# Last output projection, its norm and the first up-projections by token halves, small transfers repacked and partly on ScalarE's queue, a reordered first slot, in a two-layer hybrid decoder on eight cores

## What was changed

- The last output projection (slot 7) is computed in two halves of 256 tokens: `oa` for the first half, then `ob` for the second. A statistics matmul is fed by squares of two channel chunks at a time. `hst`, `hn` and `hm` are the norm, the addition of x, the second norm and the next input of each half. The first three up-projections of slot 8 (`ua`) start on the first half; `up` completes them.
- The loads of `xin` for that addition (`ol`) stand among the attention items, and the store that ends the feed-forward norm before it (`n1:D3`) stands after `ga:2`.
- The constants, the sample rows and the state of layer 0 are loaded on ScalarE's queue at the start; the bias tiles are loaded on that queue too, each behind the exponentials of the wave before the last that used its buffer. The table of biases is loaded by an item of its own, `bl`.
- `XRs`, `xcs`, `mms`, `rrs` and `iis` have time ahead of channel, so that the state moves as one run per partition; the value cache has a second copy with the key position first, laid out by the host.
- The order of the items of slot 0 is new.

```diff
...
-        "i1:S0 n2:S xrh:0 i1:S1 i1:S2 i1:S3 stat:S2 consts xr:0 conv:0 xr:1 xrh:1 xr:2 xrh:2 il:0 xr:3 cast:0 gate:0 cast:1 conv:1 il:1 xr:4 kvk:0 "
...
-        "ate:7 gl:4 att:5 ato:3 ats:8 ate:8 gl:5 att:6 ato:4 ato:5 att:7 gl:6 ato:6 att:8 gl:7 ato:7 ato:8 ga:0 ga:1 ga:2 ga:3 ga:4 ga:5 ga:6 ga:7 "
-        "stat:I2 out:0 out:1 out:2 cache:5 out:3 out:4 n2:I out:5 out:6 out:7"
+        "xrh:0 i1:S0 i1:S1 i1:S2 n2:S bl i1:S3 stat:S2 xr:0 consts xr:1 xr:2 conv:0 il:0 xr:3 conv:1 xrh:1 cast:0 xr:4 gate:0 cast:1 xr:5 gate:1 "
+        "xrh:2 negb lexpa:0 lscan:0 xr:6 il:1 il:2 lexpm:0 kvk:0 lexpa:1 kvv conv:2 xrh:3 cache:0 bias2 kvk:1 xr:7 lexpm:1 gag:0 q:0 cast:2 gate:2 "
...
+        "ate:7 gw sc:2 sc:3 att:5 att:6 ato:4 ate:8 i1:I3 gl:5 gl:6 att:7 ato:5 ato:6 att:8 gl:7 ato:7 ato:8 ga:0 ga:1 ga:2 ga:3 ga:4 ga:5 ga:6 "
+        "ga:7 stat:I2 out:0 out:1 out:2 out:3 out:4 n2:I out:5 cache:5 out:6 out:7"
...
-        "xr:0 up:9 up:10 kvh up:11 xr:1 up:12 up:13 up:14 up:15 up:16 up:17 up:18 xrh:0 up:19 xr:2 up:20 cache:15 xr:3 up:21 up:22 up:23 up:24 up:25 up:26 "
...
-        "att:7 gl:7 ato:7 ga:0 ga:1 ga:2 ga:3 ga:4 ga:5 ga:6 ga:7 n1:D3 out:0 out:1 out:2 out:3 out:4 out:5 out:6 out:7"
...
+        "att:1 ats:5 gl:1 ate:4 att:2 ato:0 n1:D0 att:3 ato:1 ol:0 ats:6 ato:2 gl:2 ate:5 ate:6 att:4 gl:3 n1:D1 ato:3 att:5 ol:1 ato:4 n1:D2 "
+        "att:6 ats:7 ol:2 ato:5 ate:7 gl:4 gl:5 ato:6 gl:6 att:7 gl:7 ato:7 ga:0 ga:1 ga:2 n1:D3 ga:3 ga:4 ol:3 ga:5 ga:6 ga:7 oa:0 oa:1 oa:2 oa:3 "
+        "ob:0 hst:0 ob:1 hn:0 ob:2 hn:1 ob:3 hn:2"
...
     (
...
+        "down:2 down:3 down:4 down:5 down:6 down:7 stat:D1 n1:D0 n1:D1 n1:D2 n1:D3"
...
+    if kind in ("oa", "ob"):
+        return [("wout", m[1], i)]
...
     st_h = din("st_h", [DEPTH, 128, NCH * NB])
-    st_c = din("st_c", [DEPTH, 128, NCH, 3 * NB])
...
+    cvk = din("cvk", [DEPTH, 128, NB, 256])
...

-    XRs = mk("XRs", [128, NCH, 7, NB], F32, RS)
...
+                if (s, ("ua", j)) in work:
+                    fill("W", ("u", s, j, vg), lambda k: wt[:, k, c:c + 128], lambda k: hf[:, k, half(1)], NCH, lambda t: t[:, half(1)],
+                         hneed(("O", s)), t=banks.of("u", s, j, vg))
+                    banks.give("W", "u", s, j, vg)
+                    continue
                 fill("W", ("u", s, j, vg), lambda k: wt[:, k, c:c + 128], lambda k: hf[:, k, :], NCH, lambda t: t[:, :], hneed(("O", s)))
                 if p == 0:
...
+        def half_stat(ph, pr, hv):
+            key = ("st", "O", 8, ph, hv)
+            if pr == 0:
+                t, free = banks.take("W" if hv else "N", *key, hold=bool(hv))
+                pe.wait_ge(free)
+            t = banks.of(*key)
+            pe.wait_ge(sq_ok.at("O", 8, ph, pr, hv))
+            for cc in range(2):
+                r = e.matmul(t[:, 0:256], ones_b[:], sq[sq_no["O", 8, ph, pr, hv] % 3][:, half(cc)], start=(pr == 0 and cc == 0), stop=(pr == 3 and cc == 1))
+            r.then_inc(sq_used.tick("O", 8, ph, pr, hv), 1)
+            if pr == 3 and hv:
+                banks.give("W", *key)
+
+        def out_half(s, pr, hv):
+            p, l = mixer_of(s)
+            wt = wtile(s, "wout", l, pr)
+            pe.wait_ge(w_here(s, "wout", l, pr))
+            t, free = banks.take("W", "m", s, pr, hv)
+            pe.wait_ge(free)
+            for cc in range(2):
+                fill("W", ("m", s, pr, hv), lambda k: wt[:, k, cc * 128:cc * 128 + 128], lambda k: merged[:, k, half(hv)], NCH,
+                     lambda t: t[:, half(cc)], lambda k: (merge_ok.at(s, k),), inc=(cc == 1), t=t)
+            if pr:
+                half_stat(1, pr - 1, hv)
...
+        def hst(s, v):
+            half_stat(v // 2 + 1, 3, v % 2)
+
+        def hn(s, v):
+            if v % 4:
+                half_stat(2, v % 4 - 1, v // 4)
+
+        def ua(s, j):
+            p, l = ffn_of(s)
+            hf, c = h[p % 2], (j % 2) * 128
+            for vg in range(2):
+                wt = wtile(s, "wup", l, vg * 16 + j // 2)
+                pe.wait_ge(w_here(s, "wup", l, vg * 16 + j // 2))
+                t, free = banks.take("W", "u", s, j, vg, hold=True)
+                pe.wait_ge(free)
+                fill("W", ("u", s, j, vg), lambda k: wt[:, k, c:c + 128], lambda k: hf[:, k, half(0)], NCH, lambda t: t[:, half(0)],
+                     lambda k: (h_ok.at("O", s, k, 0),), inc=False, t=t)
+
         do = {"i1": i1, "nst": nst, "n1": n1, "kvk": kvk, "kvv": kvv, "q": q, "xr": xr, "up": up, "usc": usc, "down": down, "gate": gate, "ls1": ls1,
-              "ats": ats, "att": att, "ato": ato, "gag": gag, "gl": gl, "ga": ga, "out": out}
+              "ats": ats, "att": att, "ato": ato, "gag": gag, "gl": gl, "ga": ga, "out": out, "oa": oa, "ob": ob, "hst": hst, "hn": hn, "ua": ua}
...
+        def half_square(ph, pr, hv, out, src):
+            n = sq_no["O", 8, ph, pr, hv]
+            act.wait_ge(sq_used.at(*sq_at[n - 3]))
+            e.activation(out=out(sq[n % 3]), in_=src, func=AF.Square).then_inc(sq_ok.tick("O", 8, ph, pr, hv), 1)
+
+        def out_half(s, pr, hv):
+            t = full("m", s, pr, hv)
+            half_square(1, pr, hv, lambda q: q[:], t[:, :])
+
+        def oa(s, pr):
+            if pr == 3:
+                tables(LNS)
+            out_half(s, pr, 0)
+
+        def ob(s, pr):
+            out_half(s, pr, 1)
+
+        def hst(s, v):
+            ph, hv = v // 2 + 1, v % 2
+            eps = cst[:, 1:2] if ph == 1 else cst[:, 0:1]
+            tables(LNS)
+            act.wait_ge(sq_used.at("O", 8, ph, 3, hv))
+            act.wait_ge(x_ok.at("D", 7, 7) if ph == 1 else x_ok.at(*(("O", 8, 7) if hv else ("O", 8, 7, 0))))
+            t = banks.of("st", "O", 8, ph, hv)
+            e.activation(out=rstd[:, half(hv)], in_=t[:, 0:256], func=AF.Ln, scale=1.0 / D, bias=eps).then_inc(banks.done("st", "O", 8, ph, hv), 1)
+            act.wait_ge(banks.emptied("st", "O", 8, ph, hv))
+            e.activation(out=rstd[:, half(hv)], in_=rstd[:, half(hv)], func=AF.Exp, scale=-0.5).then_inc(rstd_ok.tick("O", 8, ph, hv), 1)
+
+        def hn(s, v):
+            c2, hv = v % 4, v // 4
+            act.wait_ge(x_ok.at(*(("O", 8, 2 * c2 + 1) if hv else ("O", 8, 2 * c2 + 1, 0))))
+            half_square(2, c2, hv, lambda q: q[:].rearrange("p (c n) -> p c n", n=256), mbuf[:, 2 * c2:2 * c2 + 2, half(hv)])
...
             r.then_inc(exp_ok.tick(n), 1)
+            s2, w2 = (s, w + 2) if w < 6 else (s + 1, w - 6)
+            if w < 8 and s2 < 8:
+                e.dma_start(out=biasp[w2 % 2][:], in_=nbias[:, w2, :]).then_inc(bp_in[w2 % 2].tick(s2, w2), 16)

...
-              "ate": ate, "att": att, "ato": ato, "gag": gag, "gl": gl, "ga": ga, "out": out}
+              "ate": ate, "att": att, "ato": ato, "gag": gag, "gl": gl, "ga": ga, "out": out, "oa": oa, "ob": ob, "hst": hst, "hn": hn}
+        e.dma_start(out=smalls[0][:], in_=smalls_d[0]).then_inc(small_in.tick(), 16)
+        e.dma_start(out=xs[:].rearrange("p c n -> p (c n)"), in_=xs_d).then_inc(xs_in.tick(), 16)
+        e.dma_start(out=smalls[1][:], in_=smalls_d[1]).then_inc(const_in.tick(), 16)
+        for l in range(DEPTH):
+            e.dma_start(out=sinks[l][:], in_=sinks_d[l]).then_inc(const_in.tick(), 16)
+        e.dma_start(out=idload[:], in_=ident_d).then_inc(const_in.tick("small"), 16)
+        e.dma_start(out=XRs[:, 0:3, :, :].rearrange("p k c b -> p (k c b)"), in_=st_c[0]).then_inc(ls_in.tick(0, "c"), 16)
...
+        def hn(s, v):
+            p, l = MIX[7]
+            c2, hv = v % 4, v // 4
+            t = banks.of("m", 7, c2, hv)
+            dve.wait_ge(rstd_ok.at("O", 8, 1, hv))
+            dve.wait_ge(x_st[c2].at("D", 7))
+            for cc in range(2):
+                c = 2 * c2 + cc
+                r = e.scalar_tensor_tensor(out=mbuf[:, c, half(hv)], in0=t[:, half(cc)], scalar=smalls[l][:, SM_NMPOST + c:SM_NMPOST + c + 1],
+                                           in1=rstd[:, half(hv)], op0=ALU.mult, op1=ALU.mult)
+            r.then_inc(banks.done("m", 7, c2, hv), 1)
+            dve.wait_ge(banks.emptied("m", 7, c2, hv))
+            dve.wait_ge(xin_in[c2].at("O", 8))
+            e.tensor_tensor(out=mbuf[:, 2 * c2:2 * c2 + 2, half(hv)], in0=mbuf[:, 2 * c2:2 * c2 + 2, half(hv)],
+                            in1=xin[c2 // 2][:, 2 * (c2 % 2):2 * (c2 % 2) + 2, half(hv)], op=ALU.add).then_inc(pair_tick(x_ok, 8, c2, hv), 1)
+
+        def hm(s, hv):
+            p, l = ffn_of(8)
+            dve.wait_ge(rstd_ok.at("O", 8, 2, hv))
+            for c in range(NCH):
+                dve.wait_ge(x_ok.at(*(("O", 8, c) if hv else ("O", 8, c, 0))))
+                e.scalar_tensor_tensor(out=h[p % 2][:, c, half(hv)], in0=mbuf[:, c, half(hv)], scalar=smalls[l][:, SM_NFP + c:SM_NFP + c + 1],
+                                       in1=rstd[:, half(hv)], op0=ALU.mult, op1=ALU.mult).then_inc(
+                    h_ok.tick(*(("O", 8, c) if hv else ("O", 8, c, 0))), 1)
...
```

(120 more changed lines are left out.)

13 lines of the change are left out of this document (6 added, 7 removed), and 19 rows, old and new, of the table ORDER.

## The computation

```python
D_MODEL = 1024; BATCH = 8; SEQ = 2048; DEPTH = 2; DEC_BATCH = 128; DEC_SEQ = 4
N_HEADS = 8; N_KV = 2; HEAD_DIM = 128; WINDOW = 128; D_FF = 4 * D_MODEL
...
def _mixer(h, ...):
    proj = h @ w_in
    xr, q, k, v, g = jnp.split(proj, [c0, c1, c2, c3], axis=-1)
    g_lru, g_attn = jnp.split(g, 2, axis=-1)
    xc, conv_state = _causal_dwconv(xr, lru_conv_prev, conv_w, conv_b)
    lru_out, h_last = _rg_lru(xc, lru_h0, wr, br, wi, bi, lam, pos0)
    ...
    merged = jax.nn.sigmoid(g_lru) * (lru_out @ w_lru_o) + jax.nn.sigmoid(g_attn) * (attn @ w_attn_o)
    return merged @ w_out, h_last, conv_state, k_state, v_state

def _conv_ffn(h, prev, w_up, conv_w, conv_b, w_down):
    u = h @ w_up
    u, conv_state = _causal_dwconv(u, prev, conv_w, conv_b)
    val, gate = jnp.split(u, 2, axis=-1)
    return (jax.nn.gelu(gate, approximate=True) * val) @ w_down, conv_state

def _layer(x, ...):
    m, ... = _mixer(_rmsnorm(x, norm_mix_pre[l]), ...)
    x = x + _rmsnorm(m, norm_mix_post[l])
    f, ffn_state = _conv_ffn(_rmsnorm(x, norm_ffn_pre[l]), ffn_prev, w_up[l], ffn_conv_w[l], ffn_conv_b[l], w_down[l])
    x = x + _rmsnorm(f, norm_ffn_post[l])
```

## Baseline

| what | us |
|---|---|
| timed runs | 2945.44, 2991.94, 2710.88 |
| the profiled execution | 2701.28 |
| its span on the slowest core (core 1) | 2699.8 |
| spans of the 8 cores | 2677.4 to 2699.8 |
| TensorE matmul (PE) busy | 2487.7 (92%) |
| VectorE (DVE) / ScalarE (ACT) / GpSimd (POOL) busy | 1830.4 / 1579.2 / 696.7 |
| idle of VectorE before the bias add, for `biasp` | 39.7, 10 times |
| issue of `biasp` on SyncE's queue, x62: median / longest | 0.320 / 8.776 |
| state `XRs<-st_c` / `h0s<-st_h`, issue to landing, median of 2 | 39.4 / 42.5 |

### Profiler output for the unedited kernel

One profiled execution on the slowest core, in us unless ns is written; L12 is line 12 of the kernel. 1 busy time (PEld: TensorE's weight loads), 2 busy tenths in 40 slices (PEclk: granted clock), 3 DMA queues, 4 the chain that ended last, 5 costly groups with the idle time before them and its releaser, 6 DMA issues.

```text
span 2699.8 us, 46927 instructions; the slowest of 8 cores (2677.4 to 2699.8 us)
## 1 busy us (share of the span) xinstructions
PE 2487.7 (92%) x14512; PEld 1205.7 (45%) x14512; DVE 1830.4 (68%) x3256; ACT 1579.2 (58%) x2681; POOL 696.7 (26%) x1260
## 2 busy tenths in 40 slices
PE   4779999999988999979999999989999999998897
PEld 2345444444435545444444444445444444444343
DVE  2746777748875577764787557874887658884791
ACT  3654547745576455764559555684557655693551
POOL 0321662113232155311232113311232113221130
PEclk8889999999999999999999999999999999999898
DMA  7789988999969988898998999899998999889686
GB/s 147 152 129 181 145 149 134 188 178 168 154 110 191 178 141 150 135 206 164 170 173 149 189 193 162 150 187 169 189 162 147 196 192 167 150 172 181 143 151 140
DMA packets 141122, 440.66 MB, mean 163 GB/s; under 512 B 21968, under 2 KB 40016, under 8 KB 140368
## 3 DMA queue, kind: packets, MB, share of 16 engines
q0 software_dynamic: 95744, 335.59, 77.2%
q1 hardware_dynamic: 45136, 102.07, 13.5%
HBM read 734.70 MB, written 46.56 MB: 289 GB/s over the span
## 4 chain that ended last, share of the span: by engine, by line
PE 67%; DMA 14%; ACT 6%; issue 5%; DVE 4%; POOL 3%; SPq 1%; DVEq 0%; ACTq 0%; POOLq 0%
PE ps L627 62%; DMA wslot<-wup_r 4%; DMA biasp<-nbias 3%; DMA xin<-xp 2%; PE ps L643 2%; DMA wslot<-win_r 1%; ACT L931 1%; ACT Sb L1165 1%; DMA h0s<-st_h 1%; PE ps L771 1%; DMA xin<-xspill 1%; POOL cvs L1672 1%; POOL tmps L1670 1%; PE ps L821 1%; PE ps L843 1%
## 5 line engine op out<-in xcount | busy, mean ns | idle before, releaser
L627 PE MATMUL ps<-h,wslot 128*128 128x512 bf16 x6272 | 1436.5, 383 | 42.5 <-DMA wslot<-wup_r 14.1
L627 PEld LDWEIGHTS ps<-h,wslot 128*128 128x128 bf16 x6272 | 602.7, 98 | 750.6 <-issue 82.8
L1324 DVE SCALAR_TENSOR_TENSOR cvr<-ps,smalls,cvr 128x512 f32<-128x512 f32 x1024 | 700.7, 745 | 153.0 <-ACT cvr L1047 151.7
L1047 ACT ACTIVATE cvr<-ps,smalls 128x512 f32<-128x512 f32 x512 | 395.8, 780 | 280.8 <-PE ps L627 277.8
L627 PE MATMUL ps<-A,wslot 128*128 128x512 bf16 x2048 | 461.6, 384 | 9.6 <-DVE A L1336 7.5
L627 PEld LDWEIGHTS ps<-A,wslot 128*128 128x128 bf16 x2048 | 200.9, 99 | 256.3 <-issue 29.5
L1576 POOL DMA_DIRECT2D wslot<-wup_r x256 | 139.6, 549 | 573.0 <-PE ps L627 559.9
L1276 DVE TENSOR_TENSOR mbuf<-mbuf,rstd 128x512 f32<-128x512 f32 x128 | 82.6, 688 | 143.8 <-ACT rstd L959 143.8
L1336 DVE TENSOR_TENSOR A<-cvr 128x1024 bf16<-128x1024 f32 x128 | 168.1, 1314 | 10.3 <-ACT cvr L1058 10.3
L1218 ACT ACTIVATE sgt<-ps 128x512 f32<-128x512 f32 x120 | 71.0, 595 | 151.3 <-PE ps L627 148.3
L1165 ACT ACTIVATE Sb<-Sb,stt 128x257 f32<-128x257 f32 (+2 forms) x264 | 128.8, 495 | 33.0 <-DVE stt L1463 32.7
(11 more groups left out here) (170 smaller groups left out, 2678.3 us busy)
## 6 DMA issues: line engine op xcount, KB each, us to landing
wslot<-wup_r POOLq DMA_DIRECT2D x256, 512.0 KB, 13.1
wslot<-win_r POOLq DMA_DIRECT2D x144, 512.0 KB, 14.1
wslot<-wdn_r POOLq DMA_DIRECT2D x128, 512.0 KB, 9.9
xspill<-mbuf SPq DMA_DIRECT2D x48, 512.0 KB, 11.4
xin<-xspill SPq DMA_DIRECT2D x48, 512.0 KB, 14.0
xin<-xp SPq DMA_DIRECT2D x32, 512.0 KB, 14.3
wslot<-wlo_r POOLq DMA_DIRECT2D x32, 512.0 KB, 10.3
wslot<-wao_r POOLq DMA_DIRECT2D x32, 512.0 KB, 11.0
```

The lines of the kernel that those rows point to most:

```text
L627: r = e.matmul(out(t), lhs(k), rhs(k), start=(k == 0), stop=(k == nk - 1))
L1047: e.activation(out=cvr[:, r, vg, 0:TP], in_=t[:, :], func=AF.Identity, scale=taps(l, 2, jj), bias=tapb(l, jj)).then_inc(cv_ok.tick(s, j, v ...
L1324: x = e.scalar_tensor_tensor(out=o, in0=t[:, :], scalar=taps(l, k, jj), in1=o, op0=ALU.mult, op1=ALU.add)
```

## On the chip

The kernel now needs 0.88% less time.

The changed kernel takes 2676.34 us (median of all its executions; 2710.88 before). The ratio is 0.9912, with a 95% interval of 0.9886 to 0.9939: faster by 0.9%, where 2,650 us, about 2%, was forecast. Executions in which the cores of one die were granted a lower clock are left out of all ratios and comparisons here; of such an execution only the other die's cores enter the medians over cores, and in the last experiment's profile only cores 4 to 7 are read.

What follows compares the result with a forecast made beforehand. The prediction took TensorE to bound the long middle and busy transfer engines to limit the first slots' gain; 30 + 13 + 7 = 50 us off 2,700 us gave 2,650 us, range 2,615 to 2,690 us.

Steps and rivals of the forecast that it cites:

- First slot: Slot 0: state and bias loads on ScalarE's queue, longer packets and a new order free 30 us, limited by busy transfers.
- the 37 us of named waits: First slot: TensorE's waits of 21.0 us for the state-dependent activation and 15.7 us for the first bias waves.
- The warmer clock: First slot: a warmer clock was expected behind the freed waits; no size of its own was given.
- Middle slots: Middle slots: bias on ScalarE's queue and fewer packets give 7 us, as most of those waits never reach TensorE.
- Last projection: End of slot 7: early x reload and halves cut 21 us of TensorE idle to 8 us, gaining 13 us.
- The strongest way to the other side: ScalarE held by a full queue in 62 issues, 2 us each: about 2,770 us; slower by over 2% had chance 0.06.

Runs made afterwards that it cites:

- the last experiment: The changed kernel, but with bias tiles of slots 2, 5, 6 and 7 issued on SyncE's queue; median 2659.7 us, ratio 0.9854 to the kernel before.

## Looking back

### Why the prediction was partly wrong

**The direction was right, the size not.** 50 us were forecast and the ratio of 0.9912 is worth 24 us of 2,701. **The main cause is that the gain of the first slot and the end, 40 us on the median core, was cut by about 10 us in the middle slots, where bias tiles issued from ScalarE leave too late.** With the tiles issued in slots 2, 5, 6 and 7 put back on SyncE's queue and all else as changed, the kernel took 2659.7 us where the change took 2673.1 on the same chip, and the median over the cores 9.6 us less.

**First slot: 30 us forecast, 29.9 measured.** The forecast took the transfers for the floor, rather than the 37 us of named waits. The traces fit that: from the start to the first product of slot 1's feed-forward part the transfer engines were busy for 0.85 of the time before and 0.94 after, and TensorE's idle time fell by 25 us, less than the waits had promised. No run varied the transfers alone. That the figure came out so closely is luck: 2.2 slices of 67.5 us are 148.5 us of transfer, which at 9 tenths want 165 us of 202 and not 168, so the sum allowed 37 us, and 30 was a round figure below it. The warmer clock came too: the granted clock of that stretch rose from about 0.90 to 0.97. The parts: with the old order of items and the new loads the first 20.2 us were already there, the new order gave 9.7; with the state loads put back on SyncE's queue 6.5 us were lost (11.7 and 8.5 against runs on the same chip). The rest (longer packets, the bias tiles in slot 0, where VectorE's waits for them fell from 24.4 to 9.5 us) was not taken apart.

**Middle slots: the step that failed.** It said that moving the bias tiles to ScalarE's queue and sending fewer packets would give 7 us, since most such waits do not reach TensorE. The stretch from that product to the last bias wave of slot 7 grew by 9.9 us (6.1 by the mean of the cores). The waits themselves grew, and much of the growth reached TensorE, whose waits for the bias adds went from 7.5 to 13.1 us. What was missed is that a queue belongs to an in-order stream of instructions. SyncE issued a tile as soon as its buffer was free; ScalarE issues when its program comes to that place, behind activations, table loads and exponentials, which in one wave of slot 2 was 18.4 us after the buffer was free. In slots 2 and 4 to 7 the lead of the later waves' tiles, from issue to use, mostly fell from 13 to 25 us to 7 to 12 us, while a tile takes 9.0 us to land (10.1 before; medians on the slowest cores), so VectorE's waits in slots 1 to 7 rose from 8.2 to 20.8 us. The Trainium skill says in "DMA: Bandwidth & Descriptors", section "Issuing engines are not separate DMA queues", that transfers from any issuing engine share the same 16 engines. The two landing times fit that: the move bought 1.1 us per tile, against a lead that most of these waves had shortened by 3 to 13 us.

**The move had a good side too.** SyncE no longer stands at a wait between bias tiles, so the reload of the running x goes out up to 76 us earlier, and the x of the next pass, asked for at the same place as before, lands sooner (17.8 us after issue for its third load, 23.5 before). The passage from the last bias wave of slot 3 to the first product of slot 4 went from 109.6 to 104.3 us, and back to 111.1 with all tiles from slot 1 on in SyncE's queue. These 6.8 us are what the runs show of why the way back by slot gained 9.6 us, while the whole way back showed no gain over the change, by their ratios on two chips; the rest of that difference stays open.

**Last projection: 13 us forecast, 9.8 measured.** The forecast had the projection done near 2489 us, with the first up-projection at 2509.80; so it is in the trace (2489.05). The step that failed called all of the 21 us between them idle. TensorE waited 15.4 us of them and spent 5.2 us on statistics matmuls, which the change keeps; eight of these ran at a granted clock of 0.50. So there was less idle time to win. What was left idle was put at 8 us and is 7.1. With the early reload of x alone, without halves, 5.8 of the 9.8 us were there; the halves gave 4.0.

**The strongest way to the other side did not happen as told.** The forecast feared that ScalarE would be held by a full queue in each issue, 2 us each. The issues took 0.326 us in the median and 0.443 us at most (slowest core); no run shows that a full queue was what once held SyncE for 8.776 us. The harm was in when the issues came.

**The slowest core.** A term that the sum did not have: the median core gained 29.8 us, the slowest 25.0, as the cores drifted further apart (34.3 us, 22.3 before). The time of a run is that of its slowest core. On another chip the spread was 34 to 42 us in four executions of the changed kernel, and 18 to 42 in six of the kernel before. Why it grew was not tried and stays open.

### What to carry to other kernels

Before a transfer is moved to another engine's queue, compare when each engine's program reaches that place with when the buffer comes free. Here the engine that computes in order asked late, and the engine that only waits asked at once but held up what stood behind it. Choose slot by slot: the lead between issue and use, set against the time to land, tells which waves will wait. And before a gap of TensorE is counted as idle, take out the work that stands in it: here 5.2 of 21 us. In the first slot the transfers' busy share was a closer bound on the gain than the named waits; that is one case.

### What was not expected of the hardware

An issue can hold its queue far longer than the size of its transfer suggests: in slot 0 of the kernel before, the 64 KB of `h0s`, issued right behind 192 KB of state in short runs, held SyncE for 18.978 us, and for 0.609 us when both were contiguous per partition. The short runs are not the whole reason, as the same pair was issued in 0.913 and 0.876 us in slot 2; the rest stays open. The cores of one chip, with the same program and equal work, ended up to 34.3 us apart, and most of that grew in the middle slots: at the first product of slot 1 they were 5.3 us apart.
